# A float32 encoder step: weight sums in two buffers, and another order of DVE, ACT and PE work in the feed-forward groups

## The chip, the cores and the metric

One core of one Trainium2 chip. The metric is the device time of one execution in microseconds, and lower is better. The engines run side by side, each through its own queue in order, and meet by semaphores: TensorE (PE, matmuls into PSUM), VectorE (DVE), ScalarE (ACT), GpSimd (POOL) and SyncE (SP, which issues the DMAs).

## The reference

The reference is one layer of an encoder on 1024 prompt rows and 64 sample rows of 1024 values: RMSNorm, one projection, four attention mixers, an output projection, and then the feed-forward part, which the change concerns:

```python
xn = rms_norm(x, p['norm_ffn_g'][l])
gate = jnp.einsum('btd,df->btf', xn, p['w_gate'][l])      # D_MODEL 1024, FFN_HIDDEN 2816
up = jnp.einsum('btd,df->btf', xn, p['w_up'][l])
x = x + jnp.einsum('btf,fd->btd', jax.nn.silu(gate) * up, p['w_down'][l])
return rms_norm(x, p['final_norm_g'])
```

## The kernel before

Everything is float32. A matmul operand is held as a high part (rounded to fp32r) and a low part (value less high part), and a product is three matmuls: high by high, low by high, high by low (`split_product`, L875 to L877).

The feed-forward part has two passes over the rows: pass 0 (p = 0) takes four row tiles, 256 columns a half, pass 1 takes five, 288 columns a half (`PASS_TILES`, `PASS_COLS`). Each pass runs 11 groups (i) over 256 hidden columns each. A group has two weight matrices, gate (s = 0) and up (s = 1), each 1024 by 256. Such a product is done by seven smaller products instead of eight, from sums of quarters of the weights and of the rows (a Strassen scheme): product (s,k), k = 0 to 6, is 12 matmuls into one PSUM bank. Its weight operand is slot k of `w_hi` and `w_lo`, one set of seven slots that the two matrices share in turn. So while the products of one matrix run, the other's slots are filled one by one behind them:

- POOL makes four sums of quarters (`sum_slots`, L2043). Before, sums 0, 2 and 3 all go through the one buffer `w_sum` (sum 0 is slot 1, sum 2 is slot 2, sum 3 is slot 4); sum 1 is made in place in `w_raw` (slot 3). Sum 2 reads `w_sum` and overwrites it, so it waits until slot 1 has its low part; sum 3 waits for slot 2's.
- ACT rounds slot k into `w_hi` (`high_slot`, L1423) once product (s,k) has read the old one and the sum is there.
- DVE makes the low part (`low_slot`, L1755) and counts `w_split`, for which PE and POOL wait.

The seven products of a matrix are joined into four quarters. Products 0, 1 and 3 are copied out of PSUM by ACT (L1480), products 2, 4, 5 and 6 are added by DVE out of PSUM to a `part` (L1858), and three joins of two parts (L1827, L1830, L1833) stand between. ACT applies SiLU to the four gate quarters (L1488), DVE multiplies them by the up quarters (L1868, "gate products" here), ACT rounds the result into `h_hi` (`high_h`, L1466 and, in pass 1, 32 more columns at L1468), DVE makes `h_lo` (`low_h`, L1811 and L1815).

The down projection of group i runs in group i + 1: eight (pass 0) or ten (pass 1) down products m, called d0, d1, ... here, into banks 6 and 7, each added to `x1` by DVE (`add_down`, L1805). `downs_after` says behind which product each one stands, and PE and DVE both follow it. d0 waits for two quarters of `h_lo` and for both halves of the down weights' low part (`dn_split`; rounded by ACT at L1502, low part by DVE at L1873, `dn_lo`). d4 waits for all quarters. A down product waits for the add of the one two before it.

Products (0,0) and (0,1) of a group reuse the banks of (1,5) and (1,6) of the group before, so they wait until DVE's adds of these are done (`part_added`).

Each engine's order is written out by hand in a function `group`, and the groups run in a hardware loop (`Fori`), the first and last of a pass by themselves. SP's order per group (`load_next`): wait until gate's slots are all split, load the next gate; the same for up; wait for `dn_split`, load the next down weights.

Of the kernel before, what the change touches and what calls it, by code (L numbers as in the profile page):

```python
# [13 lines left out]
F32 = mybir.dt.float32  # L14
# [212 lines left out]
def build(nc, x_prompt, x_sample, cache_a, cache_b, cache_c, cache_d, norm_attn_g, w_in, w_out,  # L227
# [91 lines left out]
    with ExitStack() as ctx:  # L319
# [11 lines left out]
        ident = sb("ident", [P, P])  # L331
        flip = sb("flip", [P, P])
        gain_attn = sb("gain_attn", [P, ND])
# [9 lines left out]
        c_junk = sb("c_junk", [P, 64])  # L343
        lam_in = sb("lam_in", [P, 128])
        subln = sb("subln", [P, 64])
        row_inv = sb("row_inv", [P, NJ])
        low_z = sb("low_z", [P, NJ])
        row_sum = sb("row_sum", [P, NJ])
# [291 lines left out]

        def h_place(q):
# [612 lines left out]
        def _(act):  # L1254
# [216 lines left out]
            def group(p, i, first, last):  # L1471
                n = PASS_COLS[p]
                for s in range(2):
                    for k in range(7):
# [6 lines left out]
                        if s == 0 and k >= 5:  # L1481
                            for q in ((0, 1), (2, 3))[k - 5]:
                                if q == 0:
                                    act.wait_ge(part_joined, triples_to(p, i, 0, 3))
                                else:
                                    act.wait_ge(part_added, fours_to(p, i, 0, q + 1))
                                part = parts[0][q][:, 0:n]
                                act.activation(part, part, ACT.Silu).then_inc(silu_done, 1)  # L1488
# [8 lines left out]
                        if s == 1 and k in (3, 4):  # L1497
                            if k == 3:
# [3 lines left out]
                            act.copy(dn_hi[:, k - 3], down_raw[:, k - 3]).then_inc(dn_hi_ready, 1)  # L1502
# [7 lines left out]
                high_h(p, i, 2, first)  # L1510
                high_h(p, i, 3, first)
# [29 lines left out]
        def _(dve):  # L1541
# [293 lines left out]
            def group(p, i, downs, last, first=False):  # L1835


                n = PASS_COLS[p]
                for s in range(2):
                    for k in range(7):  # L1840
                        if k == 4:
                            join_parts(p, i, s, (0, 1))
                        if k == 5:
                            join_parts(p, i, s, (2,))
                        if k in (2, 4, 5, 6):
                            q = (None, None, 1, None, 1, 2, 3)[k]
                            part = parts[s][q][:, 0:n]
                            if k == 2:
                                dve.wait_ge(part_copied, triples_to(p, i, s, 1))
                                if not first:  # L1850
                                    dve.wait_ge((h_ready, prod_done)[s], quarters_to(p, i, -2))
                            elif k == 4:
                                dve.wait_ge(part_joined, triples_to(p, i, s, 2))
                            elif k == 6:
                                dve.wait_ge(part_joined, triples_to(p, i, s, 3))
                            dve.wait_ge(product_ready, products_to(p, i, s, k))
                            added = parts[s][2][:, 0:n] if k == 2 else part
                            dve.tensor_tensor(part, bank(product_bank(s, k, first), n), added, ALU.add)\  # L1858
                                .then_inc(part_added, 1)
                        if s == 1 and k >= 5:  # L1860
                            for q in ((0, 1), (2, 3))[k - 5]:
                                if q == 0:
                                    dve.wait_ge(part_joined, triples_to(p, i, 1, 3))
                                else:
                                    dve.wait_ge(part_added, fours_to(p, i, 1, q + 1))
                                dve.wait_ge(silu_done, quarters_to(p, i, q + 1))
                                gate = parts[0][q][:, 0:n]
                                dve.tensor_tensor(gate, parts[1][q][:, 0:n], gate, ALU.mult).then_inc(prod_done, 1)  # L1868
                        if k and not (last and s == 1):
                            low_slot(1 - s, k - 1, slots_to(p, i, s, k - 1))  # L1870
                        if s == 1 and k in (4, 5):
                            dve.wait_ge(dn_hi_ready, i * 2 + (22 * p + k - 3))
                            dve.tensor_tensor(dn_lo[:, k - 4], down_raw[:, k - 4], dn_hi[:, k - 4].bitcast(F32),  # L1873
                                              ALU.subtract).then_inc(dn_split, 1)
                        if downs:
                            for m in downs_after(p, s, k):
                                if downs == "first":
                                    add_down(p, m, downs_to(p, i, m - DOWNS[p] + 1), None)
                                else:
                                    add_down(p, m, downs_to(p, i, m - DOWNS[p] + 1), downs_to(p, i, m - 2 * DOWNS[p] + 1))  # L1880
                        if last and s == 1 and k < 4:
                            final(k)
                    if s == 1:
                        for q in range(3):
                            low_h(p, i, q)
                    if not (last and s == 1):
                        low_slot(1 - s, 6, slots_to(p, i, s, 6))
                low_h(p, i, 3)
# [12 lines left out]
            with dve.Fori(2, NG) as i:  # L1901
                group(0, i, "more", False)
            lows = ((1, 10, 6), (0, 10, 8), (2, 10, 8), (3, 12, 8), (4, 13, 8))
# [28 lines left out]
        def _(pool):  # L1932
# [106 lines left out]
            def sum_slots(p, i, s, which, first=False):  # L2039


                def add(out, a, b, op):
                    pool.tensor_tensor(out, a, b, op).then_inc(w_summed, 1)  # L2043

                raw = w_raw[s]
                a11, a21, a12, a22 = raw[:, 0:4, 0:P], raw[:, 0:4, P:2 * P], raw[:, 4:8, 0:P], raw[:, 4:8, P:2 * P]
                slots = i * 14 + (154 * p + 7 * s)
                sums = i * 8 + (88 * p + 4 * s)
                if 0 in which:
                    pool.wait_ge(raw_loaded[s], i * 16 + (176 * p + 16))  # L2050
                    if not first:
                        pool.wait_ge(w_split, slots - 2)
                    add(w_sum[:], a21, a22, ALU.add)
                if 1 in which:
                    pool.wait_ge(w_summed, sums + 1)
                    add(a21, a11, a21, ALU.subtract)
# [14 lines left out]
            sum_slots(0, 0, 0, (0, 1), True)  # L2071
            for j in range(NT):
                inverse_root(j, NT, sq2_done, ms2_done, rstd2_ready)
                if j == 2:
                    sum_slots(0, 0, 0, (2,), True)
# [3 lines left out]
                if j == 5:  # L2079
                    sum_slots(0, 0, 0, (3,), True)  # L2080
# [8 lines left out]
            def matrix(p, i, s, to):  # L2089


                if to is not None:
                    sum_slots(*to, 1 - s, range(4))

            def group(p, i, to):
                matrix(p, i, 0, (p, i))
                matrix(p, i, 1, to)
# [19 lines left out]
            matrix(1, NG - 1, 0, (1, NG - 1))  # L2117
            for place, j in enumerate(FINAL_ORDER):
                if place == 4:
                    matrix(1, NG - 1, 1, None)  # L2120
# [53 lines left out]
```

## Time and profile before

| | |
|---|---|
| three runs | 1619.29, 1611.39 and 1619.73 us, median 1619.29 |
| profiled execution | 1616.03 us, of which the trace's span is 1614.0 |
| busy | PE 1440.2 us (89%), DVE 1029.3 (64%), ACT 686.5 (43%), POOL 527.3 (33%) |
| feed-forward part | from about 703 us to the end of the span |

A busy PE is not PE at its peak: matmuls are pipelined and their ends are modelled. Sums over the span mix attention and feed-forward; what a group takes is read from stretches that begin and end at the same place of a group. A "stop" is a gap in PE's row of the timeline.

### The profile page before, as it was taken

Reading aid. Unit: us, or ns where it says so; the run is one execution under the profiler, and the core shown is the slowest. Engines: PE = TensorE matmul, PEld = TensorE weight load, DVE = VectorE, ACT = ScalarE, POOL = GpSimd, SP = SyncE. Lnnn points to the kernel's source line nnn. Section 1 sums busy time; section 2 is a strip of 40 time slices with the busy share of each in tenths; the row PEclk is TensorE's granted clock in tenths of the full one; section 3 lists DMA queues with packets and bytes.
Section 4 is the critical chain, followed back from the end, with each engine's and each line's share of the span. In section 5 each row is a group of like instructions: output and inputs, shape, how many; then the busy total and the mean of one; then the engine's idle time right before and its main releaser. Section 6 shows DMA issues by size and latency. Waiting matters only on the chain.

```text
span 1614.0 us, 27712 instructions
## 1 busy us (share of the span) xinstructions
PE 1440.2 (89%) x9390; PEld 1251.9 (78%) x9390; DVE 1029.3 (64%) x1877; ACT 686.5 (43%) x1604; POOL 527.3 (33%) x594
## 2 busy tenths in 40 slices
PE   6999999999999899987888888887888888888886
PEld 4988887877788676876878787786778888888885
DVE  5337646665343454587676767767877777777777
ACT  4233445555466664343343433333433333333342
POOL 6235545433321121343322322324222222222231
PEclk9999999999999999998998989989899999999998
DMA  5321011100211321013222222222132222222212
GB/s 170 110 66 43 14 60 48 29 14 15 66 34 35 96 82 40 27 53 104 79 78 78 78 78 78 78 78 78 57 101 78 78 78 75 79 66 79 67 63 111
DMA packets 93657, 110.61 MB, mean 69 GB/s; under 512 B 6024, under 2 KB 83369, under 8 KB 93565
## 3 DMA queue, kind: packets, MB, share of 16 engines
q1 hardware_dynamic: 93580, 109.61, 21.1%
q8 instruction: 46, 0.75, 0.2%
q14 instruction: 31, 0.25, 0.0%
HBM read 98.66 MB, written 10.77 MB: 68 GB/s over the span
## 4 chain that ended last, share of the span: by engine, by line
PE 38%; issue 38%; POOL 13%; DVE 6%; ACT 2%; DMA 1%; POOLq 0%; SPq 0%; DVEq 0%; ACTq 0%
PE acc L875 9%; PE acc L877 8%; PE acc L876 8%; POOL w_sum L2043 7%; PE acc L1022 5%; PE acc L1046 3%; POOL w_raw L2043 3%; PE acc L1084 3%; PE acc L1068 2%; DVE w_lo L1755 1%; DMA w_raw<-in_w_up_dram 1%; DVE low_z L1659 1%; POOL raw_below L2066 1%; DMA x_in<-in_x_prompt_dram 0%; DVE acc L1662 0%
## 5 line engine op out<-in xcount | busy, mean ns | idle before, releaser
L875 PE MATMUL acc<-ohi,w_hi 128*128 128x256 f32 (+1 forms) x1056 | 314.6, 298 | 69.3 <-DVE part L1858 64.7
L877 PE MATMUL acc<-ohi,w_lo 128*128 128x256 f32 (+1 forms) x1056 | 310.1, 294 | 0.0
L875 PEld LDWEIGHTS acc<-ohi,w_hi 128*128 128x128 f32 x1056 | 205.8, 195 | 84.3 <-DVE part L1858 53.9
L876 PE MATMUL acc<-olo,w_hi 128*128 128x288 f32 (+1 forms) x880 | 260.8, 296 | 0.0
L1805 DVE TENSOR_TENSOR x<-acc,x 128x512 f32<-128x512 f32 x198 | 136.7, 691 | 115.3 <-PE acc L877 111.6
L877 PEld LDWEIGHTS acc<-ohi,w_lo 128*128 128x128 f32 x1056 | 205.9, 195 | 0.0
L875 PE MATMUL acc<-dn_hi,h_hi 128*128 128x512 f32 x352 | 146.7, 417 | 58.7 <-DVE h_hi L1815 22.2
L1423 ACT CAST w_hi<-w_sum 128x512 fp32r<-128x512 f32 x129 | 80.1, 621 | 236.4 <-POOL w_sum L2043 193.4
L876 PEld LDWEIGHTS acc<-olo,w_hi 128*128 128x128 f32 x880 | 172.4, 196 | 5.2
L2043 POOL TENSOR_TENSOR w_sum<-w_sum,w_raw 128x512 f32<-128x512 f32 x44 | 56.9, 1292 | 343.7 <-DVE w_lo L1755 343.7
L876 PE MATMUL acc<-dn_lo,h_hi 128*128 128x512 f32 x352 | 143.8, 408 | 0.0
L877 PE MATMUL acc<-dn_hi,h_lo 128*128 128x512 f32 x352 | 143.6, 408 | 0.0
L2043 POOL TENSOR_TENSOR w_sum<-w_raw 128x512 f32<-128x512 f32 x44 | 75.6, 1718 | 198.4 <-DVE w_lo L1755 186.5
L875 PE MATMUL acc<-xhi,win_hi 128*128 128x384 f32 (+1 forms) x384 | 132.1, 344 | 6.7 <-POOL xlo L1961 3.6
L1755 DVE TENSOR_TENSOR w_lo<-w_raw,w_hi 128x512 fp32r<-128x512 f32 x176 | 132.4, 754 | 1.6 <-ACT w_hi L1423 1.4
L1990 POOL TENSOR_TENSOR row_inv<-row_sum,minus_one 128x1 f32<-128x1 f32 (+3 forms) x108 | 70.6, 661 | 186.5 <-ACT prob_slot_D L1346 104.3
L1755 DVE TENSOR_TENSOR w_lo<-w_sum,w_hi 128x512 fp32r<-128x512 f32 x132 | 90.4, 685 | 57.6 <-ACT w_hi L1423 57.6
L875 PEld LDWEIGHTS acc<-dn_hi,h_hi 128*128 128x128 f32 x352 | 69.4, 197 | 73.6 <-issue 63.6
L877 PE MATMUL acc<-xhi,win_lo 128*128 128x384 f32 (+1 forms) x384 | 126.1, 328 | 0.0
L876 PE MATMUL acc<-xlo,win_hi 128*128 128x384 f32 (+1 forms) x384 | 126.0, 328 | 0.0
L1858 DVE TENSOR_TENSOR part<-acc,part 128x256 f32<-128x256 f32 (+1 forms) x176 | 77.1, 438 | 61.0 <-PE acc L877 57.9
L1423 ACT CAST w_hi<-w_raw 128x512 fp32r<-128x512 f32 x172 | 106.0, 616 | 0.0
(244 smaller groups left out, 3432.5 us busy)
## 6 DMA issues: line engine op xcount, KB each, us to landing
w_raw<-in_w_gate_dram SPq DMA_DIRECT2D x22, 1024.0 KB, 5.3
w_raw<-in_w_up_dram SPq DMA_DIRECT2D x22, 1024.0 KB, 5.3
down_raw<-in_w_down_dram SPq DMA_DIRECT2D x44, 512.0 KB, 4.0
win_raw<-in_w_in_dram SPq DMA_DIRECT2D x22, 512.0 KB, 3.8
x_in<-in_x_prompt_dram SPq DMA_DIRECT2D x8, 512.0 KB, 6.9
wo_raw<-in_w_out_dram SPq DMA_DIRECT2D x8, 512.0 KB, 3.5
x<-in_x_prompt_dram SPq DMA_DIRECT2D x8, 512.0 KB, 4.5
out_dram<-x SPq DMA_DIRECT2D x8, 512.0 KB, 2.6
```

Of the source, the lines that this page charges most:

```text
L875: pe.matmul(out, a_hi, b_hi, start=first, stop=False)
L876: pe.matmul(out, a_hi, b_lo, start=False, stop=False)
L877: return pe.matmul(out, a_lo, b_hi, start=False, stop=last)
L1022: mm = pe.matmul(acc[0:job.rows, at:at + w], qT[job.mixer][job.p0:job.p0 + job.dim, job.q_tile, job.q_col:job.q_col + job.rows], key, star ...
L1046: mm = pe.transpose(bank(4 + n % 2, job.rows, w, (t % 4) * P), probabilities_of(job)[0:job.rows, t * P:t * P + w], ident[0:job.rows, 0:job ...
L1084: mm = pe.matmul(acc[64 * k:64 * k + 64, 6 * 512:6 * 512 + job.rows], value_rows(units[u][0], t), turned_of(u)[0:w, t, 0:job.rows], start= ...
L1423: act.copy(w_hi[:, k], w_part(s, k)).then_inc(w_hi_ready, 1)
L1755: dve.tensor_tensor(w_lo[:, k], w_part(s, k), w_hi[:, k].bitcast(F32), ALU.subtract).then_inc(w_split, 1)
L1805: dve.tensor_tensor(part, bank(6 + m % 2), part, ALU.add).then_inc(y_added, 1)
L1858: dve.tensor_tensor(part, bank(product_bank(s, k, first), n), added, ALU.add)\
L1990: ins = pool.tensor_tensor(row_inv[0:n, a.n:b.n + 1], row_sum[0:n, a.n:b.n + 1], minus_one[0:n, 0:len(units[u])], ALU.pow)
L2043: pool.tensor_tensor(out, a, b, op).then_inc(w_summed, 1)
```

## The change

There is a second sum buffer, `w_sum2`, over tiles of the attention part that were moved to lie together. Sum 2 goes into it, computed from the raw quarter and sum 1, and waits for the slot 2 of the matrix before to be split, not for its own slot 1. Sum 3 reads `w_sum2`, writes `w_sum`, and waits for slot 1. Down products stand two products later in pass 0 and one later in pass 1. ACT applies SiLU behind slots 0 to 3 of the up products instead of behind the gate products 5 and 6, rounds the down weights one product later, and rounds all four quarters of h after the last slot. DVE adds product 4 between the joins, makes slots 5 and 6 of the gate matrix and the low parts of the down weights at the end of the group, with the low parts of h ahead of them. POOL makes sums 0 to 2 of the very first matrix ahead of the RMSNorm roots. DVE's last group of pass 0 stands outside the loop.

```diff
+        sum_stack = ExitStack()
+        w_sum2 = sb("w_sum2", [P, 4, P], F32, sum_stack)
+        sum_stack.close()
...
-                return w_sum[:]
+                return (w_sum2 if k == 2 else w_sum)[:]
...
+        def sum_slots(eng, p, i, s, which, first=False):
...
+            if 0 in which:
+                eng.wait_ge(raw_loaded[s], i * 16 + (176 * p + 16))
+                if not first:
+                    eng.wait_ge(w_split, slots - 2)
+                add(w_sum[:], a21, a22, ALU.add)
+            if 1 in which:
+                eng.wait_ge(w_summed, sums + 1)
+                add(a21, a11, a21, ALU.subtract)
+            if 2 in which:
+                eng.wait_ge(w_summed, sums + 2)
+                if not first:
+                    eng.wait_ge(w_split, slots - 4)
+                add(w_sum2[:], a22, a21, ALU.subtract)
+            if 3 in which:
+                eng.wait_ge(w_split, slots + 2)
+                eng.wait_ge(w_summed, sums + 3)
+                add(w_sum[:], a12, w_sum2[:], ALU.subtract)
...
             if p == 0:
-                where = [(0, k) for k in range(1, 7)] + [(1, 0), (1, 1)]
+                where = [(0, k) for k in range(3, 7)] + [(1, k) for k in range(4)]
             else:
-                where = [(0, 1), (0, 2), (0, 3), (0, 4), (0, 5), (0, 5), (0, 6), (1, 0), (1, 1), (1, 2)]
+                where = [(0, 2), (0, 3), (0, 4), (0, 5), (0, 6), (0, 6), (1, 0), (1, 1), (1, 2), (1, 3)]
...
@@ ACT, group @@
-                        if s == 0 and k >= 5:
-                            for q in ((0, 1), (2, 3))[k - 5]:
...
-                        if s == 1 and k == 6:
-                            high_h(p, i, 0, first)
-                            high_h(p, i, 1, first)
...
+                        if s == 1 and k < 4:
+                            if k == 0:
+                                act.wait_ge(part_joined, triples_to(p, i, 0, 3))
+                            else:
+                                act.wait_ge(part_added, fours_to(p, i, 0, k + 1))
+                            part = parts[0][k][:, 0:n]
+                            act.activation(part, part, ACT.Silu).then_inc(silu_done, 1)
+                        if s == 1 and k in (4, 5):
+                            if k == 4:
                                 act.wait_ge(down_loaded, i * 32 + (352 * p + 32))
...
+                            act.copy(dn_hi[:, k - 4], down_raw[:, k - 4]).then_inc(dn_hi_ready, 1)
...
-                high_h(p, i, 2, first)
-                high_h(p, i, 3, first)
+                for q in range(4):
+                    high_h(p, i, q, first)
...
@@ DVE, group @@
                 for s in range(2):
+                    refill = not (last and s == 1)
                     for k in range(7):
+                        if k == 2:
+                            dve.wait_ge(part_copied, triples_to(p, i, s, 1))
+                            if not first:
+                                dve.wait_ge((h_ready, prod_done)[s], quarters_to(p, i, -2))
+                            from_bank(s, 2, 1, 2)
                         if k == 4:
                             join_parts(p, i, s, (0, 1))
+                            dve.wait_ge(part_joined, triples_to(p, i, s, 2))
+                            from_bank(s, 4, 1, 1)
+                            join_parts(p, i, s, (2,))
                         if k == 5:
-                            join_parts(p, i, s, (2,))
...
+                            from_bank(s, 5, 2, 2)
+                        if k == 6:
+                            dve.wait_ge(part_joined, triples_to(p, i, s, 3))
+                            from_bank(s, 6, 3, 3)
                         if s == 1 and k >= 5:
                             for q in ((0, 1), (2, 3))[k - 5]:
...
+                                times(q)
-                        if k and not (last and s == 1):
+                        if k and refill and not (s == 1 and k == 6):
                             low_slot(1 - s, k - 1, slots_to(p, i, s, k - 1))
-                        if s == 1 and k in (4, 5):
-                            dve.wait_ge(dn_hi_ready, i * 2 + (22 * p + k - 3))
...
-                    if s == 1:
-                        for q in range(3):
-                            low_h(p, i, q)
-                    if not (last and s == 1):
-                        low_slot(1 - s, 6, slots_to(p, i, s, 6))
-                low_h(p, i, 3)
+                    if s == 0:
+                        low_slot(1, 6, slots_to(p, i, 0, 6))
+                for q in (0, 1):
+                    low_h(p, i, q)
+                if not last:
+                    low_slot(0, 5, slots_to(p, i, 1, 5))
+                for q in (2, 3):
+                    low_h(p, i, q)
+                for t in range(2):
+                    low_down(t)
+                if not last:
+                    low_slot(0, 6, slots_to(p, i, 1, 6))
...
@@ POOL @@
-                if 2 in which:
-                    pool.wait_ge(w_split, slots + 2)
-                    add(w_sum[:], w_sum[:], a11, ALU.subtract)
-                if 3 in which:
-                    pool.wait_ge(w_split, slots + 3)
-                    add(w_sum[:], a12, w_sum[:], ALU.subtract)
...
-            sum_slots(0, 0, 0, (0, 1), True)
+            sum_slots(pool, 0, 0, 0, (0, 1, 2), True)
```

## Rows read from the trace of the kernel before

**Rows 1.** Windows by group: stretch, length, busy us (instructions) by engine, PEclk, DMA share, GB/s.
```profile
736.09:1086.21 350.12, 302.68 (x1945) 277.24 (x1945) 251.13 (x415) 131.94 (x270) 102.71 (x72) 0.94 0.25 81
891.81:929.78 37.97, 31.87 (x217) 29.26 (x217) 27.88 (x47) 14.66 (x30) 11.41 (x8) 1.00 0.25 83
929.78:970.07 40.29, 35.55 (x217) 32.39 (x217) 27.94 (x47) 14.65 (x30) 11.42 (x8) 0.87 0.24 78
1086.21:1137.52 51.31, 31.87 (x216) 29.29 (x217) 41.23 (x57) 17.66 (x36) 24.05 (x13) 0.89 0.23 81
1177.16:1546.38 369.22, 331.83 (x2016) 300.75 (x2016) 266.45 (x469) 138.60 (x306) 103.41 (x72) 0.97 0.24 77
1382.60:1422.79 40.19, 35.90 (x224) 32.59 (x224) 29.53 (x53) 15.39 (x34) 11.49 (x8) 1.00 0.23 78
1422.79:1464.50 41.71, 37.42 (x225) 33.77 (x225) 29.63 (x53) 15.39 (x34) 11.49 (x8) 0.96 0.23 75
1429.72:1432.90 3.18, 3.18 (x8) 2.60 (x9) 2.11 (x7) 1.83 (x4) 0.00 (x0) 0.50 0.30 50
```

**Rows 2.** PE's timeline at boundaries and stretches: start, length, instruction, idle before it and releaser.
```profile
736.09 0.55 PE L875 MATMUL acc<-ohi,w_hi 128*128 128x256 f32 x1 [8.46 <-DVE part L1858]
...
891.81 0.39 PE L875 MATMUL acc<-ohi,w_hi 128*128 128x256 f32 x1 [2.85 <-DVE part L1858]
894.64 0.35 PE L875 MATMUL acc<-ohi,w_hi 128*128 128x256 f32 x1 [1.14 <-DVE part L1858]
898.41 0.49 PE L875 MATMUL acc<-dn_hi,h_hi 128*128 128x512 f32 x1 [2.11 <-DVE h_lo L1811]
...
921.01 0.28 PE L875 MATMUL acc<-ohi,w_hi 128*128 128x256 f32 x1
922.45 0.28 PE L875 MATMUL acc<-ohi,w_hi 128*128 128x256 f32 x1
...
1382.60 0.40 PE L875 MATMUL acc<-ohi,w_hi 128*128 128x288 f32 x1 [1.06 <-DVE part L1858]
1385.43 0.40 PE L875 MATMUL acc<-ohi,w_hi 128*128 128x288 f32 x1 [0.98 <-DVE part L1858]
1389.53 0.49 PE L875 MATMUL acc<-dn_hi,h_hi 128*128 128x512 f32 x1 [2.24 <-DVE h_hi L1815]
...
1416.80 0.29 PE L875 MATMUL acc<-ohi,w_hi 128*128 128x288 f32 x1
1418.39 0.29 PE L875 MATMUL acc<-ohi,w_hi 128*128 128x288 f32 x1
...
1589.43 0.47 PE L875 MATMUL acc<-dn_hi,h_hi 128*128 128x512 f32 x1 [3.94 <-issue]
```

**Rows 3.** Waits, 774 to 1086 us: waiter, releaser, us in total, times, longest.
```profile
ACT w_hi L1423 <- POOL w_sum L2043: 75.2, 24, 5.7
```

**Rows 4.** DVE's and POOL's timeline at one boundary, and DVE's add at 921.
```profile
892.34 0.69 DVE L1755 TENSOR_TENSOR w_lo<-w_sum,w_hi 128x512 fp32r<-128x512 f32 x1
892.94 1.22 DVE L1873 TENSOR_TENSOR dn_lo<-down_raw,dn_hi 128x1024 fp32r<-128x1024 f32 x1
893.11 2.19 POOL L2043 TENSOR_TENSOR w_sum<-w_raw 128x512 f32<-128x512 f32 x1 [4.50 <-DVE w_lo L1755]
894.41 2.59 DVE L1868 TENSOR_TENSOR part<-part 128x256 f32<-128x256 f32 x2
895.37 1.35 POOL L2043 TENSOR_TENSOR w_raw<-w_raw 128x512 f32<-128x512 f32 x1
897.53 1.08 DVE L1811 TENSOR_TENSOR h_lo<-part,h_hi 128x256 fp32r<-128x256 f32 x3
...
921.31 0.43 DVE L1858 TENSOR_TENSOR part<-acc,part 128x256 f32<-128x256 f32 x1 [0.74 <-PE acc L877]
```

**Rows 5.** The tile `part`: one line's instructions, ns min/median/max, first and last start, forms.
```profile
L1858 DVE TENSOR_TENSOR part<-acc,part x176: 409/434/460, 713.2 to 1587.3; 128x256 f32<-128x256 f32 x88, 128x288 f32<-128x288 f32 x88
L1868 DVE TENSOR_TENSOR part<-part x88: 407/452/1541, 735.9 to 1588.0; 128x256 f32<-128x256 f32 x44, 128x288 f32<-128x288 f32 x44
```

More of the change, by code:

```diff
@@ L331, in build @@
         ident = sb("ident", [P, P])
+        sum_stack = ExitStack()
+        w_sum2 = sb("w_sum2", [P, 4, P], F32, sum_stack)
+        sum_stack.close()
         flip = sb("flip", [P, P])
+        lam_in = sb("lam_in", [P, 128])
+        subln = sb("subln", [P, 64])
+        c_junk = sb("c_junk", [P, 64])
+        row_inv = sb("row_inv", [P, NJ])
+        low_z = sb("low_z", [P, NJ])
+        row_sum = sb("row_sum", [P, NJ])
         gain_attn = sb("gain_attn", [P, ND])
@@ L639, in downs_to, with add @@
             return i * DOWNS[p] + (88 * p + m)
+        def sum_slots(eng, p, i, s, which, first=False):
+            def add(out, a, b, op):
+                eng.tensor_tensor(out, a, b, op).then_inc(w_summed, 1)
+            raw = w_raw[s]
+            a11, a21, a12, a22 = raw[:, 0:4, 0:P], raw[:, 0:4, P:2 * P], raw[:, 4:8, 0:P], raw[:, 4:8, P:2 * P]
+            slots = i * 14 + (154 * p + 7 * s)
+            sums = i * 8 + (88 * p + 4 * s)
+            if 0 in which:
[15 more added lines that the diff above has]
+                add(w_sum[:], a12, w_sum2[:], ALU.subtract)
         def h_place(q):
@@ L1480, in group @@
                             act.copy(parts[s][q][:, 0:n], bank(product_bank(s, k, first), n)).then_inc(part_copied, 1)
-                        if s == 0 and k >= 5:
-                            for q in ((0, 1), (2, 3))[k - 5]:
[L1483 to L1488, printed above, removed]
-                        if s == 1 and k == 6:
-                            high_h(p, i, 0, first)
-                            high_h(p, i, 1, first)
                         if not (last and s == 1):
@@ L1496, in group @@
                                       lambda c: i * 8 + (88 * p + 4 * s + 4 + c))
-                        if s == 1 and k in (3, 4):
-                            if k == 3:
+                        if s == 1 and k < 4:
[7 more added lines that the diff above has]
+                            if k == 4:
                                 act.wait_ge(down_loaded, i * 32 + (352 * p + 32))
@@ L1838, in group, with from_bank, times @@
                 n = PASS_COLS[p]
+                def from_bank(s, k, q, added):
+                    dve.wait_ge(product_ready, products_to(p, i, s, k))
+                    dve.tensor_tensor(parts[s][q][:, 0:n], bank(product_bank(s, k, first), n), parts[s][added][:, 0:n],
+                                      ALU.add).then_inc(part_added, 1)
+                def times(q):
+                    if q == 0:
+                        dve.wait_ge(part_joined, triples_to(p, i, 1, 3))
+                    else:
+                        dve.wait_ge(part_added, fours_to(p, i, 1, q + 1))
+                    dve.wait_ge(silu_done, quarters_to(p, i, q + 1))
+                    gate = parts[0][q][:, 0:n]
+                    dve.tensor_tensor(gate, parts[1][q][:, 0:n], gate, ALU.mult).then_inc(prod_done, 1)
@@ L1839, in group, with low_down @@
+                def low_down(t):
+                    dve.wait_ge(dn_hi_ready, i * 2 + (22 * p + t + 1))
+                    dve.tensor_tensor(dn_lo[:, t], down_raw[:, t], dn_hi[:, t].bitcast(F32), ALU.subtract)\
+                        .then_inc(dn_split, 1)
                 for s in range(2):
+                    refill = not (last and s == 1)
                     for k in range(7):
+                        if k == 2:
[3 more added lines that the diff above has]
+                            from_bank(s, 2, 1, 2)
@@ L1841, in group @@
                         if k == 4:
                             join_parts(p, i, s, (0, 1))
+                            dve.wait_ge(part_joined, triples_to(p, i, s, 2))
+                            from_bank(s, 4, 1, 1)
+                            join_parts(p, i, s, (2,))
                         if k == 5:
-                            join_parts(p, i, s, (2,))
[L1845 to L1859, printed above, removed]
@@ L1900, in _ @@
             group(0, 1, "first", False)
-            with dve.Fori(2, NG) as i:
+            with dve.Fori(2, NG - 1) as i:
                 group(0, i, "more", False)
+            group(0, NG - 1, "more", False)
             lows = ((1, 10, 6), (0, 10, 8), (2, 10, 8), (3, 12, 8), (4, 13, 8))
@@ L2038, in _ @@
                             inverse_sums(u)
[L2039 to L2056, printed above, removed]
-                if 2 in which:
-                    pool.wait_ge(w_split, slots + 2)
-                    add(w_sum[:], w_sum[:], a11, ALU.subtract)
-                if 3 in which:
-                    pool.wait_ge(w_split, slots + 3)
-                    add(w_sum[:], a12, w_sum[:], ALU.subtract)
             def sum_x(p, k, a, b, op):
@@ L2079, in _ @@
                 if j == 5:
-                    sum_slots(0, 0, 0, (3,), True)
+                    sum_slots(pool, 0, 0, 0, (3,), True)
                     pool.wait_ge(x_sum, 1)
@@ L2087, in _, with group @@
                     sum_x(0, 6, b21, t2, ALU.subtract)
-            def matrix(p, i, s, to):
+            def group(p, i, to):
+                sum_slots(pool, p, i, 1, range(4))
                 if to is not None:
[L2093 to L2097, printed above, removed]
+                    sum_slots(pool, *to, 0, range(4))
             group(0, 0, (0, 1))
@@ L2116, in _ @@
                 group(1, i, (1, i + 1))
-            matrix(1, NG - 1, 0, (1, NG - 1))
+            group(1, NG - 1, None)
             for place, j in enumerate(FINAL_ORDER):
-                if place == 4:
-                    matrix(1, NG - 1, 1, None)
                 inverse_root(j, 2 * NT, sq3_done, ms3_done, rstd3_ready, place)
```

18 lines of the change are left out of this document (removed).

## The prediction

> **What bounds the kernel now.** I read the windows first, cut at the start of a feed-forward group: product (0,0) of one group to product (0,0) of the next. A group of pass 0 takes 37.97 or 40.29 us, one of pass 1 40.19 or 41.71 [rows 1]; the nine of each pass take 350.12 and 369.22 us together, 38.90 and 41.02 each [rows 1]. DVE is busy for 27.88 of 37.97 us [rows 1], so no engine but TensorE (PE) is near full. Then PE's timeline: inside a group its matmuls follow one another, and it stops only where one group passes into the next. In pass 0 it waits 2.85, 1.14 and 2.11 us, for DVE's `part` (the PSUM add that frees the bank which (0,0) needs, then the one for (0,1)), then for `h_lo`, which the first down product (d0) reads [rows 2]; in pass 1 1.06, 0.98 and 2.24 [rows 2]. Each stop is about 0.2 longer, since the modelled end of a matmul lies past the start of the next. So 31.3 of 37.97 us and 35.3 of 40.19 are work, which the pitches bear out: one product of pass 0 takes 922.45 - 921.01 = 1.44 us, one of pass 1 1.59 [rows 2], and 14 x 1.44 = 20.2 leaves 11.1 for eight downs, 1.39 each.
>
> Why is DVE late there? The waits give the start of it: ACT's roundings of a sum wait 75.2 us for GpSimd (POOL) in eight groups [rows 3], and each such wait is a hole in DVE's queue too. DVE's timeline at the boundary gives the rest: the queue is full from the last adds on, with two `dn_lo` of 1.22 us ahead of the adds that PE wants, and two gate products that take 2.59 us together [rows 4], where one is done in 0.41 if nothing holds it [rows 5].
>
> **A hold that decides the sum.** The POOL sum at 893.11 takes 2.19 us, because DVE's `dn_lo` (892.94, 1.22 us) is in progress; then the gate products (894.41) wait for POOL, and POOL's next sum (895.37, 1.35) falls between the two [rows 4]. So a DVE operation with two SBUF inputs and a POOL sum exclude each other for a whole instruction, and with both queues full they alternate. An operation with one PSUM input is never held: `part<-acc,part` has 409/434/460 ns, `part<-part` 407/452/1541 [rows 5]. The Trainium skill states this in "SBUF — State Buffer", section "SBUF: two separate sides": the pair of ports shared by DVE and GpSimd is "an exclusive lock, not a bandwidth split". The rows agree. It speaks against this change: with it the sum is 1584, without it the 1507 of rival 4.
>
> **The change, part by part.** Time base: T = 0 where PE starts (1,4), the first product without a down behind it.
> - Sums from two buffers. Sum 2 no longer waits for slot 1's low part, nor sum 3 for slot 2's; sums 0, 1 and 2 run in one burst when the previous matrix's slot 4 is split, sum 3 after slot 1. ACT's wait for POOL and DVE's behind it (75.2 us over eight groups [rows 3]) go. Same number of sums, so POOL's own work stays at 11.4 us a group [rows 1]. What comes: a third sum in the burst, and that burst lies where DVE is fullest.
> - Later downs. PE runs the same count of products in a row without a down (seven in pass 0, six in pass 1), moved by two and by one product. PE now reaches d0 after (0,3) in pass 0: T + 7 x 1.44 = 10.1; after (0,2) in pass 1: 6 x 1.59 = 9.5.
> - DVE's order in the tail: joins, adds and gate products first, then low_h 0 and 1, slot 5, low_h 2 and 3, both `dn_lo`, slot 6. The two `dn_lo` leave the way of the adds, but d0 waits for both of them, so they are now last ahead of it. Queued behind them: slot 6, used long after. SP's down loads go out after `dn_lo`, later than now, but what they bring is read a whole group later, and the gate load behind them waits for slot 6 anyway; the DMA share is 0.25 [rows 1]. Cover gone, each microsecond of lateness would be one of PE.
> - SiLU moved to the up matrix's first four products, ACT's `h_hi` behind slot 6: ACT is busy 14.66 of 37.97 us [rows 1] and these are read later than before: nothing. If that cover failed, one operation of about 0.4 us a quarter.
> - POOL's first three sums ahead of the RMSNorm roots, the memory move, one group out of DVE's loop: nothing, between -1 and +1 us.
>
> **DVE's tail worked out, pass 0.** A result is added 0.3 us after its product (921.31 against 921.01) [rows 2, 4]. Pitches from rows 4: a 512-column low part 0.60 (892.34 to 892.94), a 256-column one 0.34 ((1.08 - 0.41)/2), `dn_lo` 1.14. The add of the last down starts at 0.3 and ends at 0.9; two joins in a chain 0.45 each (an unheld one's 0.41 [rows 5] and a semaphore), (1,4)'s add 0.34, third join 0.34: 2.5. Slot 3: 3.1. Product (1,5) is ready at 2 x 1.44 + 0.3 = 3.2: its add, 3.5; two gate products, 4.2. PE wants that bank at 4.3: no stop. Slot 4 starts at t = 4.2 and releases the burst. (1,6)'s add, from PSUM, at 4.8 to 5.1; PE wants it at 5.8: no stop. So the stops of 2.85 and 1.14 vanish. Then, counted from t: sum 0 runs from 0.8 to 2.1, gate product 2 ends at 2.35; sum 1 to 3.5, gate product 3 to 3.8; sum 2 to 4.9, low_h 0 to 5.2 (each pair costs 1.4, as 2.59 for two shows). Then low_h 1 (0.34), slot 5 (0.60), low_h 2 and 3 (0.68), two `dn_lo` (2.3): 9.1. d0 at 4.2 + 9.1 = 13.3 instead of 10.1: **one stop of 3.2 us** in place of three.
> Without any hold the same chain ends at t + 5.9 = 10.1: no stop. So the unknown cost of the burst lies between 0 and 3.2; I take 3.2, since the row of 2.59 is this very case with two sums.
> Pass 1 has an eighth more columns: by estimate 0.37 for a gate product or an add, and four more pieces of 32 columns at 0.1; t = 4.6, end t + 9.5 = 14.1 against 9.5: **4.6 us** (without holds 1.5).
> Afterwards DVE has slack: a product and its down take PE 2.8 us, and DVE's share of them is 0.6 + 0.6 + 0.34. Sum 3 lies in that slack.
>
> **The sum.** Group of pass 0: 31.3 + 3.2 + 0.1 = 34.6. Of pass 1: 35.3 + 4.6 = 39.9. On top the clock: 929.78:970.07 has PEclk 0.87 and costs 2.3 us more than its neighbour at 1.00, 1422.79:1464.50 at 0.96 costs 1.5, and just behind such a stop the granted clock reads 0.50, the 1.2 GHz level [rows 1]. It falls in some groups only. For the new single stops I charge 1.5 at half the boundaries of pass 0 and at each of pass 1 (a stop of 4.6 is longer than any of the three now). Pass 0: 9 x (35.35 - 38.90) = -32. Pass 1: 9 x (41.4 - 41.02) = +3.
> Ends: the first boundary of pass 0 stops for 8.46 now [rows 2], behind POOL waits of the same kind; with the same walk (0,0) comes 5 us earlier: -5. The turn from pass 0 to 1 (51.31 us [rows 1]) keeps its long stop, since x sums of POOL hold DVE there too: -2. Pass 1's first group has no downs and gains its waits: -4. The last tail (3.94 [rows 2]) has `dn_lo` last and a final scaling behind its last down, and its group has the 4.6: +4.
> Together -36, I say -35: the profiled execution's 1616.03 us (span 1614.0) becomes 1581. The median of the runs, 1619.29, is 3 above it, so I forecast **1584**.
>
> **Rivals.**
> 1. The clock stays at full (each stop is one, not three): no charge of 1.5. Another -7, -13 and -2, 1562. For: one group of each pair in rows 1 runs at 1.00 with three stops. Against: the 4.6.
> 2. The clock falls at each boundary, and longer, as in pass 0 now: +2.3 in each of pass 0 (-18), twice 1.5 in pass 1 (+17), the ends together -6: about 1612. For: the 4.6. Against: those same groups at 1.00.
> 3. Slower: the clock falls so far that it eats the gain. At full clock the whole is worth 57 us over 20 boundaries; each must lose 2.9 us, that is 5.7 us at 0.50 behind d0, where PE has no slack. If a single long stop brings 10 us at 0.50, 5 a boundary: 1619 - 57 + 100 = 1662. Against: the falls shown cost 1.5 to 2.3 [rows 1].
> 4. No hold in the burst: stops 0 and 1.5, another -29 and -28, with no clock charges -20 more: about 1507. Against: rows 4 and 5.
> 5. It doesn't do what it says: DVE is late for another reason and (0,0) still waits. Then only the POOL waits go and d0 waits as long as now: within 8 us of 1619. Against: the walk above has the adds ready before PE in both passes.
>
> **How the numbers follow.** Forecast case (1575 to 1600) 0.56, rival 1 0.14, rival 2 0.12 (half of it above 1611), rival 3 0.06, rival 4 0.04, rival 5 0.08. The range 1559 to 1612 takes in rivals 1 and 2. A change within 0.5% (8 us) can't be told from none: faster 0.80 (forecast, rivals 1 and 4, half of 2), within 0.13 (the other half, nearly all of 5), slower 0.07.
>
> **What would show it.** Right: PE's stops for `part` gone, one stop at d0 with DVE's `dn_lo` as its releaser, 3 us in pass 0 and 4.6 in pass 1; gate products 2 and 3 and low_h 0 lengthened to over 1 us; no ACT wait for POOL sums. Wrong: stops for `part` left (rival 5); a d0 stop near 0 or 1.5 (rival 4); PEclk of a pass under 0.90 (rival 3).

## The result and the profile after

After: **1604.93 us**, median of ten runs (1601.16 to 1606.95), against 1618.75 for before in the same measurement: a ratio of 0.9915, 95% interval 0.9899 to 0.9932. The kernel became 13.8 us faster; 35 were forecast. The profiled execution took 1606.25 us, its span is 1604.5.

PE's waits in the whole span of after (us in total, times, longest): what PE waits for at a boundary is now `dn_lo` at d0, 96.4 us in 22 stops; the wait for `part` of [rows 2] occurs once, at the first boundary.

```profile
PE acc L906 <- DVE dn_lo L1883: 96.4, 22, 13.6
...
PE acc L906 <- DVE part L1869: 4.1, 1, 4.1
```

The windows (columns as in [rows 1]) run from d0 of one group to d0 of the next, since that is where PE now stops: both passes, nine groups each, then a group of each, and two stretches in which the granted clock was low, at the d0 of 893.50 and at the one of 929.62.

```profile
746.75:1076.48 329.73, 300.74 (x1944) 278.07 (x1945) 258.04 (x415) 129.89 (x271) 100.21 (x72) 0.93 0.26 86
1164.17:1540.33 376.16, 334.87 (x2016) 306.71 (x2017) 272.56 (x469) 138.01 (x305) 96.25 (x72) 0.94 0.23 75
893.50:929.62 36.12, 32.91 (x217) 30.59 (x217) 28.17 (x47) 14.39 (x31) 11.53 (x8) 0.94 0.27 87
1331.54:1373.00 41.46, 36.88 (x225) 33.77 (x225) 30.28 (x53) 15.39 (x34) 10.68 (x8) 0.95 0.23 76
894.58:897.99 3.41, 3.41 (x16) 3.22 (x15) 3.26 (x6) 0.00 (x0) 1.59 (x1) 0.50 0.83 307
928.71:935.54 6.83, 5.92 (x20) 5.25 (x21) 5.26 (x11) 1.37 (x4) 1.59 (x1) 0.50 0.68 228
```

A group of pass 0 takes 329.73 / 9 = 36.64 us, one of pass 1 376.16 / 9 = 41.80. No group of either pass runs at a granted clock of 1.00: at every d0 stand 3.41 or 6.83 us at 0.50, the 1.2 GHz level. They begin up to 2.5 us ahead of d0, while PE still stands, or up to 1.1 us after it. In [rows 1] some groups were at 1.00.

PE at T = 880.05, where (1,4) starts, then at d0 behind it and at a d0 of pass 1; below, the tail of DVE and POOL's burst ahead of the first of the two:

```profile
880.05 0.28 PE L906 MATMUL acc<-ohi,w_hi 128*128 128x256 f32 x1
...
893.50 0.49 PE L906 MATMUL acc<-dn_hi,h_hi 128*128 128x512 f32 x1 [3.24 <-DVE dn_lo L1883]
...
1373.00 0.79 PE L906 MATMUL acc<-dn_hi,h_hi 128*128 128x512 f32 x1 [4.58 <-DVE dn_lo L1883]
```
```profile
884.13 0.69 DVE L1782 TENSOR_TENSOR w_lo<-w_sum,w_hi 128x512 fp32r<-128x512 f32 x1
884.73 0.42 DVE L1869 TENSOR_TENSOR part<-acc,part 128x256 f32<-128x256 f32 x1
885.07 2.85 DVE L1879 TENSOR_TENSOR part<-part 128x256 f32<-128x256 f32 x2
887.84 1.86 DVE L1838 TENSOR_TENSOR h_lo<-part,h_hi 128x256 fp32r<-128x256 f32 x2
889.62 0.68 DVE L1782 TENSOR_TENSOR w_lo<-w_raw,w_hi 128x512 fp32r<-128x512 f32 x1
890.22 0.75 DVE L1838 TENSOR_TENSOR h_lo<-part,h_hi 128x256 fp32r<-128x256 f32 x2
890.89 2.35 DVE L1883 TENSOR_TENSOR dn_lo<-down_raw,dn_hi 128x1024 fp32r<-128x1024 f32 x2
...
884.90 1.30 POOL L648 TENSOR_TENSOR w_sum<-w_raw 128x512 f32<-128x512 f32 x1 [6.25 <-DVE w_lo L1782]
886.27 1.36 POOL L648 TENSOR_TENSOR w_raw<-w_raw 128x512 f32<-128x512 f32 x1
887.80 1.28 POOL L648 TENSOR_TENSOR w_sum<-w_raw 128x512 f32<-128x512 f32 x1 [0.16 <-POOL w_raw L648]
```

The prediction's walk along DVE's tail stands nearly to the tenth: slot 4 at T + 4.1 (walked 4.2), gate products 2 and 3 and low_h 0 drawn out by POOL's three sums, d0 at T + 13.45 (walked 13.3). The stops are 3.2 and 4.6, as forecast.

### The profile page after: what moved, and what is told of

Read it like the earlier page. It is cut to its first block, busy times and chain, and to the rows that moved or that the text cites. A ratio compares the mean times of both kernels' runs of the same rounds, so it can differ in the third digit from the quotient of the medians.

```text
span 1604.5 us, 27823 instructions
## 1 busy us (share of the span) xinstructions
PE 1453.5 (91%) x9390; PEld 1271.2 (79%) x9390; DVE 1047.6 (65%) x1877; ACT 684.9 (43%) x1604; POOL 517.2 (32%) x594
## 4 chain that ended last, share of the span: by engine, by line
PE 73%; DVE 16%; issue 5%; ACT 2%; POOL 2%; DVEq 1%; DMA 0%; SPq 0%; POOLq 0%; ACTq 0%
PE acc L906 20%; PE acc L907 18%; PE acc L908 18%; PE acc L1053 5%; DVE part L1879 3%; PE acc L1077 3%; DVE dn_lo L1883 3%; PE acc L1115 3%; DVE h_lo L1838 2%; DVE w_lo L1782 2%; PE acc L1099 2%; DVE part L1857 1%; PE acc L1230 1%; DVE low_z L1686 1%; DVE acc L1689 1%
## 5 line engine op out<-in xcount | busy, mean ns | idle before, releaser
L906 PE MATMUL acc<-dn_hi,h_hi 128*128 128x512 f32 x352 | 153.8, 437 | 96.4 <-DVE dn_lo L1883 96.4
L906 PEld LDWEIGHTS acc<-ohi,w_hi 128*128 128x128 f32 x1056 | 209.8, 199 | 16.3 <-issue 9.0
L648 POOL TENSOR_TENSOR w_sum<-w_raw 128x512 f32<-128x512 f32 x88 | 119.8, 1361 | 290.2 <-DVE w_lo L1782 249.4
L906 PEld LDWEIGHTS acc<-dn_hi,h_hi 128*128 128x128 f32 x352 | 73.1, 208 | 111.8 <-issue 79.4
L648 POOL TENSOR_TENSOR w_sum<-w_raw,w_sum 128x512 f32<-128x512 f32 x44 | 60.8, 1382 | 300.5 <-DVE w_lo L1782 300.5
L1511 ACT COPY part<-acc 128x256 f32<-128x256 f32 (+1 forms) x132 | 51.0, 386 | 238.4 <-PE acc L908 190.4
L907 PE MATMUL acc<-dn_lo,h_hi 128*128 128x512 f32 x352 | 149.5, 425 | 0.0
L908 PE MATMUL acc<-dn_hi,h_lo 128*128 128x512 f32 x352 | 147.9, 420 | 0.0
L1782 DVE TENSOR_TENSOR w_lo<-w_raw,w_hi 128x512 fp32r<-128x512 f32 x176 | 135.9, 783 | 0.0
```

The costliest lines, as they stand in the source:

```text
L648: eng.tensor_tensor(out, a, b, op).then_inc(w_summed, 1)
L906: pe.matmul(out, a_hi, b_hi, start=first, stop=False)
L907: pe.matmul(out, a_hi, b_lo, start=False, stop=False)
L908: return pe.matmul(out, a_lo, b_hi, start=False, stop=last)
L1511: act.copy(parts[s][q][:, 0:n], bank(product_bank(s, k, first), n)).then_inc(part_copied, 1)
L1782: dve.tensor_tensor(w_lo[:, k], w_part(s, k), w_hi[:, k].bitcast(F32), ALU.subtract).then_inc(w_split, 1)
```

## The experiments

Ratios are to the kernel before, measured beside each, with their 95% interval; "after" stands at 0.9915. Every kernel computes the whole result. Code is cut to the lines that matter. The question is where 21 of the 35 us went when the stops came out as walked. My theory was the clock: it falls at d0 at every boundary, where half of pass 0's had been charged. The rival: the groups hold more PE time than the walk has.

**1. Keep TensorE fed ahead of d0.** Dummy matmuls (256 columns) into d0's own bank, 24 a group in pass 0 and 36 in pass 1, fill the time in which PE would stand at d0. So that d0's bank is free for them, the wait for that bank's last add comes ahead of the down product's other waits; everything else is as after.

```diff
+ for _ in range(fill_up):
+     pe.matmul(bank(6, 256), ohi[...128], ohi[...256], start=True, stop=True)
  if m == 0:
      pe.wait_ge(dn_split, splits)
...
```

> The changed kernel with 24 (pass 0) and 36 (pass 1) matmuls of 256 columns into bank 6 in front of d0, inside the loops over groups; d0 overwrites them. At 0.12 us each they take 2.9 and 4.3 us of the stops of 3.21 and 4.58 us. Nothing of the computation is left out. Theory (the stops were sized right, and what was missing is the clock that falls behind each of them): the granted clock of a group stays at 1.00, a group takes 34.6 to 34.8 us in pass 0 instead of 36.64 and 39.9 to 40.1 in pass 1 instead of 41.80, and the whole about 35 us less than the changed kernel, near 1570. Rival (the groups are longer for another reason, and the clock only goes along): 36.6 and 41.8 us a group as now, near 1605.

Measured: 1561.55 us, ratio 0.9638 (0.9607 to 0.9669). Windows from d0 to d0, eight groups of each pass:

```profile
783.14:1059.27 276.13, 274.26 (x1921) 256.43 (x1921) 230.09 (x369) 115.34 (x241) 90.05 (x64) 1.00 0.28 91
1183.94:1502.84 318.90, 317.47 (x2081) 295.26 (x2081) 248.03 (x417) 122.64 (x271) 85.70 (x64) 1.00 0.24 79
```

And d0 in PE's timeline:

```profile
852.17 0.49 PE L906 MATMUL acc<-dn_hi,h_hi 128*128 128x512 f32 x1 [0.23 <-DVE dn_lo L1888]
```

d0 still comes when DVE lets it (the releaser is the same), but the clock is at 1.00 and the groups take 276.13 / 8 = 34.52 and 318.90 / 8 = 39.86 us: the walk's 34.6 and 39.9 at full clock. The clock therefore costs 36.64 - 34.52 = 2.1 us a group in pass 0 and 41.80 - 39.86 = 1.9 in pass 1, and work that is thrown away makes the kernel 43 us faster. The Trainium skill has the rule in "Perfetto Trace Analysis", section "Matmul Optimizations": TensorE scales its power with its use, so matmuls should come back to back in batches. This pair of traces agrees: the granted clock is 0.93 and 0.94 in the two passes of after and 1.00 in both here.

**2. Move the burst out of DVE's tail.** POOL's first sums of a burst wait until `dn_lo` is split, so that no sum runs beside the gate products, and the clock's cause, the stop, goes with it.

```diff
+ pool.wait_ge(dn_split, i * 2 + 22 * p)      # not in group (0,0)
  sum_slots(pool, p, i, 1, range(4))
```

> The changed kernel with one wait more: GpSimd begins the four sums of an up matrix only when both low parts of the down weights are made (dn_split), so that the burst of three sums lies behind DVE's tail and not in it. Theory (DVE's tail is long because it alternates with the burst): gate products 2 and 3 and low_h 0 back to 0.42 us, the stop at d0 0 to 0.3 us in pass 0 instead of 3.21 and 1.5 in pass 1 instead of 4.58, groups of 31.5 and 36.8 to 37.5 us, the whole near 1515 to 1520. Rival (the tail is as long by DVE's own work, and the sums only fill holes): stops of 3.2 and 4.6 stay, near 1605; or the sums then come too late for ACT, and PE stops for w_lo in the up products.

Measured: 1525.55 us, ratio 0.9426 (0.9395 to 0.9456). Windows: a group of pass 0 from d2 to d2 and eight of them, and a group of pass 1:

```profile
814.70:848.30 33.60, 31.74 (x216) 29.29 (x216) 26.50 (x47) 14.26 (x30) 11.98 (x8) 1.00 0.28 95
781.12:1052.85 271.73, 256.76 (x1729) 236.72 (x1729) 210.04 (x369) 114.11 (x240) 96.18 (x64) 0.99 0.28 93
1239.80:1276.60 36.80, 35.37 (x224) 32.57 (x225) 27.95 (x53) 15.25 (x34) 12.08 (x8) 1.00 0.27 85
```

PE's waits from 760 to 1460 us (10.5 of the first line is the turn):

```profile
PE acc L906 <- DVE dn_lo L1883: 23.9, 10, 10.5
PE acc L906 <- DVE x L1832: 16.7, 9, 1.9
```

One boundary of pass 0 in the timeline of DVE, then of POOL; below, all gate products of after and of this kernel (ns min/median/max):

```profile
835.34 0.76 DVE L1879 TENSOR_TENSOR part<-part 128x256 f32<-128x256 f32 x2
...
846.43 1.22 DVE L1782 TENSOR_TENSOR w_lo<-w_sum,w_hi 128x512 fp32r<-128x512 f32 x1 [1.84 <-ACT w_hi L1454]
847.57 0.68 DVE L1832 TENSOR_TENSOR x<-acc,x 128x512 f32<-128x512 f32 x1
...
840.57 2.10 POOL L648 TENSOR_TENSOR w_sum<-w_raw 128x512 f32<-128x512 f32 x1 [11.65 <-DVE dn_lo L1883]
```
```profile
L1879 DVE TENSOR_TENSOR part<-part x88: 410/454/1550, 737.0 to 1574.6; 128x256 f32<-128x256 f32 x44, 128x288 f32<-128x288 f32 x44
...
L1879 DVE TENSOR_TENSOR part<-part x88: 410/436/455, 733.0 to 1492.1; 128x256 f32<-128x256 f32 x44, 128x288 f32<-128x288 f32 x44
```

The two gate products take 0.76 us where they took 2.85, none of all 88 takes over 0.455, and d0 stops 0.03 us in pass 0 and 1.43 in pass 1. So the hold makes all of pass 0's stop and 3.15 of pass 1's 4.58; the 1.43 left is the length of DVE's own work (walked without holds: 0 and 1.5). What I had not listed is the second line of waits: PE now stops 1.8 us at d2, whose bank is freed by the add of d0 (`x`), and that add (847.57) stands in DVE's queue behind slot 2's low part (846.43), which waits for the later sum. At 1.8 us the clock fell at three of nine stops of pass 0 (0.99 over eight groups), at 1.43 at none of nine in pass 1.

**3. The new order with the old buffer.** All of after except the separate buffers: sum 2 again waits for slot 1's low part, and only two sums fall into DVE's tail.

```diff
  if 2 in which:
-     eng.wait_ge(w_summed, sums + 2)
-     add(w_sum2[:], a22, a21, ALU.subtract)
+     eng.wait_ge(w_split, slots + 2)
+     add(w_sum[:], w_sum[:], a11, ALU.subtract)
  ...   # sum 3 as in before, too
```

> The changed kernel with the first part of the change undone: one sum buffer, sum 2 after slot 1 and sum 3 after slot 2, as before; the order of DVE, ACT and the downs as changed. Theory (only the order and the hold count, and a third sum in the burst is a loss): the burst has two sums, the stop at d0 falls to about 2.0 us in pass 0 and 3.4 in pass 1, no stop for part; the whole 20 to 34 us less than the changed kernel, 1571 to 1585. Rival (the separate buffers are what brings the gain): ACT's waits for GpSimd make DVE late again, stops for part of 1 to 3 us come back, and the whole is near 1618.

Measured: 1568.38 us, ratio 0.9687 (0.9656 to 0.9718), 2.3% under after, some 37 us. Windows of six groups of pass 0, then of one of pass 1:

```profile
849.27:1054.53 205.26, 190.04 (x1296) 175.38 (x1297) 166.74 (x277) 85.93 (x180) 64.52 (x48) 1.00 0.28 92
1222.37:1262.74 40.37, 36.88 (x224) 34.06 (x225) 29.08 (x53) 15.41 (x34) 10.47 (x8) 0.94 0.23 78
```

PE's waits from 820 to 1054 us, which take in these six stops, and of ACT's the one on POOL:

```profile
PE acc L903 <- DVE dn_lo L1880: 14.0, 6, 2.4
...
ACT w_hi L1451 <- POOL w_sum L648: 64.9, 20, 4.4
```

ACT's wait for POOL is back (64.9 us in this stretch), and PE stands less than in after all the same. The stop at d0 is 2.3 us (14.0 / 6), the clock stays at 1.00 in these six, and the group is 205.26 / 6 = 34.2. In pass 1 the stop is 3.5 and the clock falls at seven of nine.

**4. The new kernel with the old places of the down products.** As after, but `downs_after` as in before.

```diff
- where = [(0, k) for k in range(3, 7)] + [(1, k) for k in range(4)]
+ where = [(0, k) for k in range(1, 7)] + [(1, 0), (1, 1)]
  ...   # pass 1 likewise
```

> The changed kernel with the downs at their old places (d0 after (0,1) in both passes). Theory: DVE's tail is bound to product (1,5) and stays as it is, so PE reaches d0 two products (2.9 us) earlier in pass 0 and one (1.6) in pass 1 and waits that much longer: stops of 6.1 and 6.2 us; 40 us more than the changed kernel, some 10 more if the clock stays low for longer: 1645 to 1655. Rival (the tail moves with the downs): stops of 3.2 and 4.6 as now, near 1605.

Measured: 1663.39 us, ratio 1.027 (1.0235 to 1.0305). PE's waits over eight groups of pass 0:

```profile
PE acc L906 <- DVE dn_lo L1883: 51.6, 8, 6.5
```

The windows of eight groups of each pass:

```profile
783.86:1107.43 323.57, 271.88 (x1729) 249.97 (x1729) 234.14 (x369) 116.86 (x240) 87.32 (x64) 0.89 0.24 78
1243.99:1595.70 351.71, 302.56 (x1793) 277.01 (x1793) 243.35 (x417) 123.97 (x272) 86.66 (x64) 0.91 0.22 72
```

The stop grows by the two products that PE no longer has ahead of d0 (3.2 + 2 x 1.44 = 6.1; measured 6.45), and the clock falls further. The later places are worth some 57 us within the new order.

**5. The separate buffers in the old order.** Before, with `w_sum2` and the new `sum_slots` alone.

```diff
- pool.wait_ge(w_split, slots + 2)
- add(w_sum[:], w_sum[:], a11, ALU.subtract)
+ pool.wait_ge(w_summed, sums + 2)
+ add(w_sum2[:], a22, a21, ALU.subtract)
  ...   # sum 3 as in after, too
```

> The kernel before with the separate sum buffers alone; the order of DVE, ACT and the downs stays as before. Theory (the buffers free DVE ahead of the boundary, but put a third sum into the burst in its tail): the stop for (0,0) goes, one of 1 to 1.5 us for (0,1) stays behind the second dn_lo, and the stop at d0 grows to about 4 us; in sum 5.3 us of stops in pass 0 instead of 6.1 and about 5.2 in pass 1 instead of 4.3: within 0 to 15 us above the kernel before, 1618 to 1635. Rival (the buffers bring the gain by themselves): some 14 us less than the kernel before, near 1605.

Measured: 1630.42 us, ratio 1.0081 (1.0054 to 1.0107): slower than before. PE's waits from 760 to 1094 us, eight d0 and nine boundaries for `part`:

```profile
PE acc L878 <- DVE h_lo L1814: 25.5, 8, 3.2
PE acc L878 <- DVE part L1861: 18.0, 18, 1.4
```

The timeline of DVE and POOL at one boundary, where POOL's third sum now follows at once:

```profile
894.02 2.59 DVE L1871 TENSOR_TENSOR part<-part 128x256 f32<-128x256 f32 x2
...
894.98 1.35 POOL L2046 TENSOR_TENSOR w_raw<-w_raw 128x512 f32<-128x512 f32 x1
896.49 1.27 POOL L2046 TENSOR_TENSOR w_sum<-w_raw 128x512 f32<-128x512 f32 x1 [0.16 <-POOL w_raw L2046]
```

The windows of eight groups of pass 0 and nine of pass 1:

```profile
780.99:1094.49 313.50, 272.00 (x1729) 248.25 (x1729) 234.05 (x369) 118.38 (x240) 94.66 (x64) 0.94 0.24 80
1185.16:1564.14 378.98, 340.30 (x2016) 308.55 (x2017) 272.51 (x469) 139.85 (x306) 105.56 (x72) 0.95 0.22 75
```

The stop at (0,0) doesn't go but shrinks to 0.83 us, the one at (0,1) stays at 1.14, the one at d0 grows from 2.11 [rows 2] to 3.19: 5.2 in all against 6.1. PE stands 0.9 us less in a group, and the group is still longer, 313.50 / 8 = 39.2 for 38.9; in pass 1 it stands as long as before (4.3, but 3.3 of it at d0, which was 2.24) and takes 378.98 / 9 = 42.1 for 41.0. The clock now falls at each d0; in before it fell in five of the nine groups of pass 1.

**6. Both together, taken further.** As in experiment 2, with the add of d0 ahead of slot 2's low part in DVE's queue, and pass 1's down products one product later still.

```diff
+ down_first = bool(downs) and s == 0 and k == 3
- if k and refill and not (s == 1 and k == 6):
+ if k and refill and not (s == 1 and k == 6) and not down_first:
      low_slot(1 - s, k - 1, slots_to(p, i, s, k - 1))
  ...   # the adds of this k
+ if down_first:
+     low_slot(1 - s, k - 1, slots_to(p, i, s, k - 1))
```

> The kernel of e2 (sums of the up matrix behind the down weights' low parts) with two moves more: DVE adds d0 ahead of slot 2's low part, so that d2 of pass 0 doesn't wait for that add behind the late sums (1.85 us a group in e2), and in pass 1 the downs start one product later, behind (0,3), which covers the 1.43 us that are left at d0. Theory: a group of 31.4 to 31.8 us in pass 0 instead of 33.6 and 35.3 to 35.6 in pass 1 instead of 36.8; -18 and -12 us, about 1495. Rival (the late sums then hold another operation on which PE waits, w_lo of the up slots or a later add): groups of 33 us or more, and near 1515.

Measured: 1513.15 us, ratio 0.9357 (0.9328 to 0.9387); 1495 was expected. PE's waits from 760 to 1461 us:

```profile
PE acc L906 <- DVE x L1832: 21.1, 18, 1.3
```

DVE's timeline ahead of one d3, which PE starts at 853.95:

```profile
850.93 0.41 DVE L1854 TENSOR_TENSOR part<-part 128x256 f32<-128x256 f32 x1
...
851.93 0.42 DVE L1869 TENSOR_TENSOR part<-acc,part 128x256 f32<-128x256 f32 x1
...
852.60 0.69 DVE L1782 TENSOR_TENSOR w_lo<-w_raw,w_hi 128x512 fp32r<-128x512 f32 x1
853.20 0.69 DVE L1832 TENSOR_TENSOR x<-acc,x 128x512 f32<-128x512 f32 x1
```

The stops at d0 and d2 are gone, and the next in the row shows: d3 waits 1.3 us in pass 0 and 1.0 in pass 1 for the add of d1 (853.20), which stands behind the joins, an add and slot 3. None of these eighteen stops lowered the clock. A wait that I took away uncovered the one behind it for the second time.

**7. That add first as well.**

```diff
+ if k == 4 and s == 0 and downs:
+     for m in downs_after(p, s, k):
+         ...   # add_down(p, m, ...), as in its old place
  if k == 4:
      join_parts(p, i, s, (0, 1))
...
- if downs:
+ if downs and not (k == 4 and s == 0):
      for m in downs_after(p, s, k):
```

> The sums held back to d0's parts, d0's sum added ahead of slot 2's low part and pass 1's down products one product later, as in the run before; now the sum of d1 too is added ahead of the two joins of the gate (or up) parts instead of behind the joins, the sum of product 4 and slot 3's low part. The whole result is computed. In the run before, TensorE stopped 1.31 to 1.34 us at d3 in pass 0 and 1.02 us in pass 1, and d3's wait was released by the sum of d1, which VectorE began 4.7 us after d1 had ended. Theory (the stop is VectorE's order and nothing else): d3's stop falls to 0.1 us or less in both passes, groups measure 33.03 - 1.33 = 31.7 us in pass 0 and 36.53 - 1.02 = 35.5 us in pass 1, no stretch at half clock in the groups, and the time is 1513 - 10 x 1.33 - 10 x 1.02 = about 1490 us (1485 to 1495). Rival (VectorE's queue has no room left here, so that the stop only moves): the joins and the sum of product 4, each 0.7 us later, or slot 3's low part, hold a later product by about as much, groups stay within 0.3 us of 33.0 and 36.5, and the time stays between 1508 and 1516 us.

Measured: 1493.28 us, ratio 0.9227 (0.9206 to 0.9249). Windows of one group of each pass:

```profile
850.64:882.36 31.72, 31.68 (x216) 29.24 (x216) 26.54 (x47) 14.27 (x30) 12.01 (x9) 1.00 0.31 99
1194.80:1230.90 36.10, 35.51 (x225) 32.48 (x225) 28.43 (x53) 15.14 (x34) 11.97 (x9) 1.00 0.27 87
```

PE's waits from 770 to 1460 us (10.5 of the first line is the turn):

```profile
PE acc L906 <- DVE dn_lo L1883: 10.9, 2, 10.5
PE acc L1228 <- DVE x L1832: 5.5, 10, 0.6
```

Pass 0 has no stop left: PE is busy for 31.68 of 31.72 us. In pass 1 a stop of 0.6 us stayed, at a down product of the short token tile, again for an add; the expected 35.5 became 36.1. The time is 125 us under before and 7% under after: the change's own parts, with the burst moved to where DVE has room and two adds in the order in which PE asks for them.

## Why the prediction came out as it did

- **Stops for `part` vanish: right.** One stop at d0 with `dn_lo` as releaser: right, 3.2 and 4.6 us, as worked out. The hold by POOL's burst, which the sum hung on, is shown by experiment 2; rival 4 (no hold) is out in after, and its stops of 0 and 1.5 became true where the burst was moved. Rival 5 (the change doesn't do what it says) is out by the waits. In after, 42 of the 88 gate products and 21 of the 88 low parts of h took 1.37 to 1.55 us for an unheld 0.41, that is three held operations in 21 of the 22 groups. The rule of the Trainium skill in "SBUF — State Buffer", section "SBUF: two separate sides", held there each time.
- **The group at full clock: right.** 34.52 and 39.86 (experiment 1) for 34.6 and 39.9.
- **The clock charge: the failed step.** I charged 1.5 us at half of pass 0's boundaries, 0.75 a group, and 1.5 at each of pass 1. It measures 2.1 and 1.9, and the clock falls at each boundary of both passes. The groups are 36.64 where 35.35 was said (nine times 1.3: 11.6 us) and 41.80 where 41.4 was said (3.6 us). This is rival 2's mechanism, at its price in pass 0 and below it in pass 1 (1612 was said for it). What misled me was counting: before had three stops and groups at 1.00 [rows 1], so I held one stop to be milder than three. The rows spoke against that charge: before's nine groups of pass 0 take 38.90 us each where one at full clock takes 37.97 [rows 1], so the clock already cost 0.93 a group with no stop above 2.85, more than the 0.75 charged for 3.2. The runs speak for the longest single stop: at stops of 1.0 to 1.4 us (experiments 2 and 6) the clock fell at none of 27, at 1.8 to 2.4 (experiments 2 and 3, pass 0) at 4 of 18, at 3.5 (experiment 3, pass 1) at 7 of 9, at 3.2 to 4.6 in after and 3.2 to 3.3 in experiment 5, with shorter stops beside it, at every one, and at 6.1 to 6.5 (experiment 4) it fell at every one and cost the most (0.89). Why two stops of 3.5 were let pass where 3.2 never was is open.
- **The ends: -7 said, -1 measured.** Cut at (0,0), as the sum was, the first boundary gave 3.1 us where 5 was said: (0,0)'s stop fell by 4.4, from 8.46 [rows 2] to 4.05, but a stop ahead of it, for the rows' `xs_even`, grew from 0.70 to 1.76. The turn with pass 1's first group gave 4.1 where 6 was said (1086.21 to 1177.16 before, 1067.29 to 1154.17 after), and the tail behind the last (0,0) took 6.1 more where 4 was said. With PE kept fed (experiment 1) turn and tail were each about 3 us shorter than in after, more than the 1.9 and 2.1 that they miss by, so there too it is the clock.
- **Ahead of the feed-forward part.** Up to the feed-forward part the two kernels do the same work, yet the profiled execution of after reaches it at 707.37, 4.2 us later than the one of before (703.17). Its granted clock was at 0.50 in five stretches up to 700 us, 30.7 us together, one of them from 273.36 to 280.19; before has one of 6.83. Executions differ by as much: the experiments' traces with the same code as after up to there reach the part at 703.46 (experiment 2) to 708.54 (experiment 6). Whether the change has a share in it is open. The medians, 13.8 apart, are 4.0 further apart than the two profiled executions (9.8). Cut at (0,0), the groups miss by 12.0 and 4.0 us; with the ends and this the four items make 12.0 + 4.0 + 5.9 + 4.2 = 26 us, and -36 + 26 = -10.
- **Which part does what.** The order with the later down products gives 3.1% on the old buffer (experiment 3). The separate buffers cost 0.8% alone (experiment 5) and 2.3% within that order (experiment 3): they end a wait of ACT for POOL that PE could afford and bring a third sum into DVE's fullest stretch. I had both halves of that, the 75.2 us of [rows 3] and the third pair, and didn't set them against each other.

## What to carry to other kernels

A resource freed earlier lets its producer run earlier: ask where that lands. Here POOL's sums landed on DVE's critical tail, and a wait in the right place was worth 79 us more than no wait at all. When PE stands at a boundary, cost the stop twice, as standing and as lost clock at it, by the longest stop and what stops of that length cost in the traces; and when a stop is taken away, walk on to the next product that needs a bank, since its add is queued by the same engine.

## What was not expected of the hardware

With stops of 3.2 and 4.6 us the granted clock was at 0.50 for 3.41 or 6.83 us at each of eighteen d0; 24 to 36 dummy matmuls a group kept it at 1.00 and saved 43 us. The clock can also differ between executions of the same code: 0.50 from 273.36 to 280.19 in after, 1.00 in experiment 2, which has the same code up to there, with PE busy for 6.83 and 6.14 us of the stretch.
